# Moving loads and splits in a hybrid decoder step: first FFN, latent stage, attention and tail

## What was changed

It moves work in five places. In the first FFN, the read-back of the kept rows (KEPT_AT) begins four chunks later, one weight split goes ahead of an input sum, the sums of w_down's first step go from the gate half to the up half, and the next gate weights are loaded ahead of the store of those sums. In the latent stage the query's squares and sums go one step sooner, and late latent splits go ahead of the row work of the same step. The key splits of page pairs 0 to 3 are spread over the latent and query stages (before, all stood at attention's start), and the first head's prompt scores are issued in one piece ahead of the page scores. Stream items 10 to 14, and the gathers from page pair 6 on, wait for the first page scores or for a head's exponentials. In the tail, fewer items are split ahead during the output projection, three are split between the norm's mean and its root, and GpSimd's share begins at item 28 and no more at item 20.

```diff
-KEPT_AT = {13 + 2 * t: t for t in range(8)}
+KEPT_AT = {17 + 2 * t: t for t in range(8)}
...
             if self.is_first(st):
                 self.load_down(sp, 0)
+                self.load_weights(sp, st + 1, 0)
             self.store_down(sp, st - 1)
             self.load_down(sp, st)
-            if not self.is_last(st):
+            if not (self.is_first(st) or self.is_last(st)):
                 self.load_weights(sp, st + 1, 0)
...
                 if n >= 4:
-                    if n == 6 and self.is_first(st):
-                        for which in range(4):
-                            self.down_sum(dve, 0, which)
                     self.weight_lo(dve, st, 1, n - 4)
...
             self.block_taken(dve, st, odd, 1, 2)
+            if self.is_first(st):
+                for which in range(4):
+                    self.down_sum(dve, 0, which)
             self.block_taken(dve, st, odd, 1, 3)
...
+                self.weight_lo(dve, 1, 0, 0)
                 self.x_sums(dve, 3)
-                self.weight_lo(dve, 1, 0, 0)
...
     def query_sum(kc):
-        if kc == 5:
+        if kc == 7:
...
-            latent_unit(pe, k, step, query_sum if step == QUERY_STEPS[-1] + 2 else None)
+            latent_unit(pe, k, step, query_sum if step == QUERY_STEPS[-1] + 1 else None)
...
 def latent_act(act, k):
-        if step == QUERY_STEPS[-1] + 1:
+        if step == QUERY_STEPS[-1]:
             act.wait_ge(s["qa_taken"], 3)
             act.activation(k.qa_sq, k.qa, ACT.Square).then_inc(s["qa_square"], 1)
...
+        if step >= k.tiles:
+            if step == tasks + 2:
+                keys_hi(act, k, 0)
+            turned(step - 3)
...
 def latent_dve(dve, k):
+        if step == QUERY_STEPS[-1] + 2:
+            query_norm()
+        if step >= QUERY_STEPS[-1] + 2:
+            if step == tasks + 3:
+                keys_lo(dve, k, 0)
+            lo(step - 4)
         if step == k.tiles:
             dve.wait_ge(s["lat_unit_taken"], k.tiles)
             latent_take(dve, k, step, chain)
-        if step == QUERY_STEPS[-1] + 2:
-            query_norm()
-            lo(step - 4)
         if step <= tasks:
             finish(step - 1)
-        if step >= 4 and step != QUERY_STEPS[-1] + 2:
+        if 4 <= step < QUERY_STEPS[-1] + 2:
             lo(step - 4)
...
-        early = [0, 1, 2, 3, 4, 0, 1, 2]
-        late = [5, 6, 3, 4, 0, 1, 2, 7, 10, 12, 8, 9, 11]
+        early = [0, 1, 2, 3, 4, 0, 1, 2, 3, 4]
+        late = [3, 4, 0, 1, 2, 7, 10, 12, 8, 9, 11, 5, 6]
...
-FIRST_POOL_ITEM = 20
+FIRST_POOL_ITEM = 28
...
-    return (4, 5, 6, 7, 2, 3, 0, 1)[n % 8]
+    return (4, 5, 6, 7, 2, 3, 1, 0)[n % 8]
...
-    if n == 6:
-        pe.wait_ge(s["lat_lo"], latent_tasks(k))
+    if n in (6, 7):
+        pe.wait_ge(s["lat_lo"], latent_tasks(k) - 7 + n)
...
 def query_dve(dve, k):
-        if n == ROTATE_AT + 3:
-            rotary_parts()
+        if n == ROTATE_AT:
+            keys_lo(dve, k, 1)
+        if n in (ROTATE_AT + 3, ROTATE_AT + 5):
+            rotary_parts((n - ROTATE_AT - 3) // 2)
+        if n in (ROTATE_AT + 7, ROTATE_AT + 9):
+            sample_rotary_parts((n - ROTATE_AT - 7) // 2)
...
 def query_act(act, k):
+            keys_hi(act, k, 1)
...
+        if n in (ROTATE_AT + 7, ROTATE_AT + 11):
+            keys_hi(act, k, 2 + (n - ROTATE_AT - 7) // 4)
...
 def keys_hi(act, k, w):
     pair_landed(act, k, w)
-    if w == 1:
-        act.wait_ge(k.s["w_used"], RAW_ITEMS)
...
 def attend_pe(pe, k):
+        if it == 0:
+            scores(it, 2)
         sample(it, 0)
         if 0 <= h < heads:
             fill(h, 1)
-        if it < heads:
+        if 0 < it < heads:
             scores(it, 2)
...
 def attend_act(act, k):
-    for w in range(ROUND_PAIRS[0], ROUND_PAIRS[1]):
-        keys_hi(act, k, w)
...
+        if it == 0:
+            exp(it)
         if it < ROUNDS:
             copy_scores(it)
...
-        if it < heads:
+        if 0 < it < heads:
             exp(it)
...
 def attend_dve(dve, k):
-    for w in range(ROUND_PAIRS[0], ROUND_PAIRS[1]):
+    for w in range(2, ROUND_PAIRS[1]):
         keys_lo(dve, k, w)
...
 def attend_pool(pool, k):
     for w in range(EARLY_PAIRS, PAIRS):
+        if w == ROUND_PAIRS[2]:
+            pool.wait_ge(s["new_score"], 1)
...
 def tail_items(k):
-        ahead = min(AHEAD_ITEMS[0] + max(at - k.heads, 0), AHEAD_ITEMS[1])
+        late = at - (k.heads + k.kc - 1)
+        ahead = AHEAD_ITEMS[0] if late < 0 else min(AHEAD_ITEMS[0] + 2 + late // 2, AHEAD_ITEMS[1])
...
 def tail_sp(sp, k):
     for i in range(10, FIRST_TAIL_ITEM):
+        if i == 10:
+            sp.wait_ge(s["new_score"], 1)
+        if i >= 12:
+            sp.wait_ge(*s.at("exp_done", i - 11))
         stream_load(sp, k, i)
...
 def tail_dve(dve, k):
     def norm(which):
...
+        if which == 0:
+            for i in plan.get(k.heads + k.kc - 1, ()):
+                stream_lo(dve, k, i)
         dve.wait_ge(s["var_root"], which + 1)
...
-        for i in plan.get(at - 1, ()):
+        for i in plan.get(at - 1, ()) if at != k.heads + k.kc else ():
             if not k.stream.by_pool[i]:
                 stream_lo(dve, k, i)
```

More of the change, by code:

```diff
@@ L2078, in latent_act, with turned @@
     s, tasks = k.s, latent_tasks(k)
-    for step in range(tasks + 4):
+    def turned(v):
+        act.wait_ge(s["lat_turned"], v + 1)
+        src, hi, lo = latent_parts(k, v)
+        if v == 0:
+            act.wait_ge(s["lat_pads"], 2)
+        hi_part(act, hi, src).then_inc(s["lat_hi"], 1)
+    for step in range(tasks + 3):
         u = step
         if step == QUERY_STEPS[-1] + 1:
-            act.wait_ge(s["qa_taken"], 3)
-            act.activation(k.qa_sq, k.qa, ACT.Square).then_inc(s["qa_square"], 1)
+            act.wait_ge(s["qa_sum"], 1)
+            act.activation(k.qa_root, k.ps[:, QUERY_BANKS[0], 0:NOWN], ACT.Sqrt, bias=k.rms_eps[:, 0:1],
+                           scale=1.0 / k.q_w).then_inc(s["qa_root"], 1)
+        if step >= k.tiles:
+            if step == tasks + 2:
+                keys_hi(act, k, 0)
+            turned(step - 3)
         if u < tasks:
@@ L2103, in latent_act @@
             hi_part(act, k.v[0:n, 0, value_slot(k, v), :], k.lat_row[0:n, v % 3, 0:k.rank]).then_inc(s["lat_v_hi"], 1)
-        if step == QUERY_STEPS[-1] + 1:
[L2105 to L2114, removed]
+        if step == QUERY_STEPS[-1]:
+            act.wait_ge(s["qa_taken"], 3)
+            act.activation(k.qa_sq, k.qa, ACT.Square).then_inc(s["qa_square"], 1)
+        if 3 <= step < k.tiles:
+            turned(step - 3)
 def latent_dve(dve, k):
@@ L2478, in rotate, with rotary_parts, sample_rotary_parts @@
         dve.tensor_tensor(k.rot, k.rot, k.swapped, ALU.add).then_inc(s["rotated"], 1)
-    def rotary_parts():
-        dve.wait_ge(s["qp_hi"], 6)
[L2483 to L2488, removed]
+    def rotary_parts(par):
+        rows, others = slice(64 * par, 64 * par + 64), slice(64 - 64 * par, 128 - 64 * par)
+        dve.wait_ge(s["qp_hi"], par + 1)
+        lo_part(dve, k.qp[others, :, par, :], k.rot[rows], k.qp[rows, :, par, :]).then_inc(s["qp_lo"], 1)
+    def sample_rotary_parts(par):
+        rows = slice(64 * par, 64 * par + 64)
+        dve.wait_ge(s["qp_hi"], 6)
+        lo_part(dve, k.q_s[0:64, 2, 32 + par:40:2], k.rot[rows, :, P], k.q_s[rows, 2, par:8:2]).then_inc(s["qz"], 1)
     dve.wait_ge(s["lat_unit_done"], latent_tasks(k))
@@ L3003, in attend_dve @@
                 values_lo(dve, k, w)
+        if it == 0:
+            row_max(it)
         if it < ROUNDS:
```

## The computation

```python
# layer 0
h = _pool_mixer(x, hist, pool_w, pool_scale)
x = _layer_norm(ALPHA * x + h, ln_g[0, 0], ln_b[0, 0])
x = _layer_norm(ALPHA * x + (silu(x @ w_gate) * (x @ w_up)) @ w_down, ln_g[0, 1], ln_b[0, 1])
# layer 1
kv = x @ wkv_a
ckv, kpe = _rms_norm(kv[..., :256], kv_norm), _rope(kv[..., 256:], pos)
q = (_rms_norm(x @ wq_a, q_norm) @ wq_b).reshape(bsz, n, 8, 128 + 64)
q_lat, q_pe = einsum('blhn,rhn->blhr', q[..., :128], wkv_b[:, :, :128]), _rope(q[..., 128:], pos)
s = (q_lat . ckv + q_pe . kpe) * SM_SCALE             # over past and new keys, causal
o = softmax(s) . ckv
h = einsum('blhr,rhv->blhv', o, wkv_b[:, :, 128:]).reshape(bsz, n, 1024) @ wo
x = _layer_norm(ALPHA * x + h, ln_g[1, 0], ln_b[1, 0])
x = _layer_norm(ALPHA * x + (silu(x @ w_gate) * (x @ w_up)) @ w_down, ln_g[1, 1], ln_b[1, 1])
```

## The kernel as it stood

| | before |
|---|---|
| median of 3 executions | 1180.27 us (1176.06 to 1181.86) |
| the profiled execution's own time | 1179.86 us |
| its span on the slowest core (core 5) | 1178.0 us |
| spans of cores 0 to 7 | 1163.0, 1158.0, 1168.7, 1160.1, 1173.5, 1178.0, 1164.7, 1168.3 us |
| TensorE busy | 1100.2 us (93%) |
| VectorE, ScalarE, GpSimd busy | 805.8, 449.5, 297.9 us |
| mean granted TensorE clock, core 5 | 0.963 |

### Profiler output for the unedited kernel

One profiled execution on the slowest core, in us unless ns is written; L12 is line 12 of the kernel. 1 busy time (PEld: TensorE's weight loads), 2 busy tenths in 40 slices (PEclk: granted clock), 3 DMA queues, 4 the chain that ended last, 5 costly groups with the idle time before them and its releaser, 6 DMA issues. The chain is left out here.

```text
span 1178.0 us, 18822 instructions; the slowest of 8 cores (1158.0 to 1178.0 us)
## 1 busy us (share of the span) xinstructions
PE 1100.2 (93%) x7606; PEld 1025.2 (87%) x7606; DVE 805.8 (68%) x1274; ACT 449.5 (38%) x690; POOL 297.9 (25%) x278
## 2 busy tenths in 40 slices
PE   7999998999999999999989999999878999699985
PEld 6988998999999999999767887778866898599985
DVE  2898956657656765766645775897655877788873
ACT  2443322223222222323343343333545666455551
POOL 0573113332233323231000000004652200223230
PEclk7999998999999999999989999999979999799988
DMA  8232064475346426635998587402493207388830
GB/s 263 88 143 72 1 188 134 126 206 173 102 138 206 130 84 198 189 95 195 281 317 242 160 254 201 138 19 68 134 308 105 90 1 234 110 268 280 257 123 19
DMA packets 105302, 186.75 MB, mean 159 GB/s; under 512 B 8624, under 2 KB 58184, under 8 KB 102392
## 3 DMA queue, kind: packets, MB, share of 16 engines
q1 hardware_dynamic: 102656, 175.06, 48.4%
q0 software_dynamic: 2560, 10.49, 2.8%
HBM read 147.73 MB, written 38.34 MB: 158 GB/s over the span
## 5 line engine op out<-in xcount | busy, mean ns | idle before, releaser
L213 PE MATMUL ps<-split 128*128 128x262 f32 (+6 forms) x1652 | 515.6, 312 | 16.6 <-DVE split L206 12.6
L215 PE MATMUL ps<-split 128*128 128x262 f32 (+6 forms) x1652 | 511.9, 310 | 0.0
L214 PE MATMUL ps<-split 128*128 128x262 f32 (+6 forms) x1652 | 511.1, 309 | 0.0
L213 PEld LDWEIGHTS ps<-split 128*128 128x128 f32 x1652 | 315.7, 191 | 34.1 <-DVE split L206 14.0
L214 PEld LDWEIGHTS ps<-split 128*128 128x128 f32 x1652 | 315.2, 191 | 12.9
L215 PEld LDWEIGHTS ps<-split 128*128 128x128 f32 x1652 | 314.4, 190 | 13.3
L201 ACT ACTIVATE split<-plain 128x1024 fp32r<-128x1024 f32 (+5 forms) x176 | 173.4, 996 | 321.1 <-PE ps L215 81.9
L206 DVE TENSOR_TENSOR split<-plain,split 128x1024 fp32r<-128x1024 f32 (+4 forms) x175 | 207.2, 1196 | 93.4 <-ACT split L201 92.2
L2351 PE MATMUL ps<-late,late 128*128 128x260 f32 x608 | 155.0, 293 | 9.9 <-DVE late L206 4.6
L2352 PE MATMUL ps<-late,late 128*128 128x260 f32 x608 | 151.6, 290 | 0.0
L206 DVE TENSOR_TENSOR late<-late,late 128x1024 fp32r<-128x1024 f32 (+5 forms) x142 | 118.8, 847 | 23.2 <-ACT late L201 16.0
(11 more groups left out here) (243 smaller groups left out, 1350.5 us busy)
## 6 DMA issues: line engine op xcount, KB each, us to landing
late<-in_stream SPq DMA_DIRECT2D x86, 512.0 KB, 4.8
plain<-h_ops SPq DMA_DIRECT2D x77, 256.0 KB
plain<-w_gate SPq DMA_DIRECT2D x22, 512.0 KB
plain<-w_up SPq DMA_DIRECT2D x22, 512.0 KB
h_ops<-plain SPq DMA_DIRECT2D x11, 1024.0 KB, 10.1
plain<-w_down SPq DMA_DIRECT2D x11, 1024.0 KB
d_ops<-plain SPq DMA_DIRECT2D x11, 1024.0 KB, 11.6
plain<-d_ops SPq DMA_DIRECT2D x44, 256.0 KB
```

The costliest lines, as they stand in the source:

```text
L213: pe.matmul(out, still[0], moving[0], start=start, stop=False)
L214: pe.matmul(out, still[0], moving[1], start=False, stop=False)
L215: return pe.matmul(out, still[1], moving[0], start=False, stop=stop)
```

## A guess before measuring

TensorE, busy 93% of the span, was taken as the bound, with only idle and following half-clock stretches to win. Terms 6 + 3 + 3 + 5 = 17 us took 1180.3 to 1163 us, range 1153 to 1175.

## On the chip

Faster: a run takes 0.95% less time than it did.

The changed kernel takes 1171.5 us (median of 20 executions, 1166.0 to 1251.0) where the kernel before, run beside it, took 1183.57 us. The ratio is 0.9905, with a 95% interval of 0.9881 to 0.9929: about 11 us of 1183.57, where 17 us were forecast.

A forecast was written before the change was run, and what follows sets the result against it.

The forecast's parts named there:

- The first FFN step: First FFN step: w_down sums moved back let splits and next gate load go some 5 us sooner; 6 us.
- the slowest core keeps nearly all: Whole kernel: the other cores have the last three terms too, so the slowest core keeps nearly all of 17 us.
- Latent stage and attention: Latent stage and first page scores: earlier query normalisation and splits, about 3 us; key splits moved earlier, about 3 us.
- latent splits that go a step sooner: Latent stage, 840 to 870 us: query normalisation and splits go a step sooner, worth about 3 us.
- the wait of 3.81 us at the page scores: First page scores: two of four key pairs split during query units, next scores fill the wait; about 3 us.
- The projections: First tail projections: three VectorE splits move into the norm's wait, GpSimd takes none, residuals are not held back; about 5 us.
- The strongest way to slower: First gate units: late loads and postponed splits make VectorE the limit; 17 us given back, 5 more, 1185 us; slower: 0.04.

## Review

### Why the prediction was right in direction and 8.5 us too low

The main cause of the outcome: the time is that of the slowest of eight cores, and in 20 of 22 executions of the changed kernel (27 of 32 before) that is a core whose TensorE is granted a clock of 0.81 for some 160 us in the first FFN steps, for some 140 us in the tail, or both (an 0.81 stretch). Under the early stretch the new first FFN step is worth 0.6 us, at full clock 5.0 us. On cores without a stretch the change takes 17.7 us off the span (1163.6 to 1145.9 us, means over all comparable executions); on the slowest core it takes off 11.8 us (1177.5 to 1165.6 us).

The forecast time, 1163 us, lies 8.5 us below the measured 1171.5 us. 3.3 us of that lie in the kernel before, which took 1183.57 us beside the changed one and 1180.27 us when the forecast was made; the rest is the gain, 12 us by the medians where 17 us were forecast.

Stage by stage, over the eight profiles (the old or the new form of each stage, whatever else was changed; number of cores in brackets; the first step is counted from the 150th to the 300th TensorE product of the first FFN, its end from the 1300th to the latent stage; the four cores of one longer die are left out where their stage is not that of the others):

| stretch | old form | new form | difference | forecast |
|---|---|---|---|---|
| first FFN step, clock 1.0 | 64.2 us (18) | 59.2 us (16) | -5.0 us | -6 us |
| first FFN step, clock 0.81 | 62.8 us (6) | 62.2 us (24) | -0.6 us | -6 us |
| end of the first FFN | 254.1 us (32) | 248.6 us (28) | -5.5 us | none |
| latent stage and attention, quicker die | 144.4 us (12) | 141.4 us (20) | -3.0 us | -6 us |
| latent stage and attention, slower die | 150.7 us (12) | 147.9 us (16) | -2.9 us | -6 us |
| value and output projection | 31.3 us (28) | 26.2 us (32) | -5.1 us | -5 us |
| norm's sums to the first gate product | 8.1 us (28) | 7.5 us (32) | -0.6 us | in the -5 us |

- **The first FFN step: mechanism right, reach wrong.** The prediction said that the w_down sums on VectorE delay the weight splits and so the next load, and that moving them ends TensorE's pause. The trace shows it: the load goes out at 160 instead of 171 us on a core at full clock (some 3 us of it from an earlier start), and the step is 5.0 us shorter. The step of the prediction that failed is the next one, that "the slowest core keeps nearly all". The profile that it read was one in which no core had an 0.81 stretch, and its slowest core was the one with the longest pause. Usually the slowest core has a stretch, and where it is the early one the step gave 0.6 us (62.8 to 62.2 us): the pause was already mostly hidden, since under 0.81 TensorE was idle for only 0.4 to 1.4 of 120 us in the kernel before. With this part alone put back to its old form, the kernel took 0.9842 of the time before (0.9774 to 0.9911), no worse than the whole change (0.9905, 0.9881 to 0.9929). The stretch as such costs both kernels alike: from the 300th to the 1300th product 376.1 us without and 381.0 us with the early one, from the first gate product to the end some 155 us without and 160 us with the late one.
- **The end of the first FFN: not in the sum.** The diff moves the read-back of the kept rows by four chunks, and the prediction gave it no term. It is worth 5.5 us: with this one constant put back, the stage took 254.1 us instead of 248.6 us. The waits of TensorE in the kernel before had shown the place: 3.6 us for ScalarE's copy between 530 and 620 us on core 5.
- **Latent stage and attention: mis-sized, 3 us for 6 us.** The prediction took 3 us for latent splits that go a step sooner and 3 us for the wait of 3.81 us at the page scores. The first came: the latent transposes wait 0.5 us for splits on each core, where they waited 4.0 us. But the query products behind them now wait 3.0 to 4.9 us for latent splits (0.6 to 3.8 us before), and the next head's scores 2.5 us (0.5 to 2.0 us before). And the wait at the page scores, gone now, was not that of every core: 3.5 to 8.0 us in sum on cores 4, 5 and 7, 1.1 to 2.0 us on the other five. The slower die of an execution needs some 6.4 us more than the other in both kernels; what slows it was not tested. Of the paced loads no run isolates the part.
- **The projections: right in mechanism and size.** 5.1 us of 5 forecast, and 0.6 us more on the way to the first gate product. The mechanism is that of the prediction: with the old tail restored, TensorE waited 3.8 us for residuals again, where 0.3 us are left. The Trainium skill's page "SBUF — State Buffer", section "Who interferes with whom", says that a VectorE tensor_tensor with both inputs in SBUF contends with GpSimd's reads. The traces agree: splits of 1.22 us took 3.29 us (kernel before) and 3.42 us (old tail restored) while GpSimd also split, and 1.22 to 1.23 us in the projections of the new tail.
- **The strongest way to slower did not come about.** It was that the postponed splits make VectorE the limit of the first gate units. The time from the first gate product to the end is 155.3 us on cores without a stretch in the tail with the new tail (22 cores), and 155.2 us with the old (18): the postponed splits are caught up without loss.

So 17 us was near what a core without a stretch gained (17.7 us), but in part by luck and from other terms than named: 5.0 + 5.5 + 3.0 + 5.7 = 19.2 us by the stages. Where the early stretch falls, the terms sum to 0.6 + 5.5 + 2.9 + 5.7 = 14.7 us, and to 9.2 us without the 5.5 us that the prediction did not have.

What stays open: cores with two stretches fell by only 9.7 us, 5 us less than the terms give. In part the groups are not alike: 36 of the 40 cores with two stretches before were cores 0 to 3, and 14 of the 40 after. With both kernels beside each other on one chip, the group fell by 12.2 us and the slowest core by 14.8 us (ratio 0.987, 0.983 to 0.991). Cores with at least one stretch were 144 of 256 before (56%) and 120 of 176 after (68%); whether fewer pauses bring more stretches, these numbers do not settle.

### What to carry to other kernels

One profile shows one execution: before summing waits on its slowest core, look whether that core is the usual slowest one, by the clocks and spans of all cores over several executions. A pause of TensorE that waits for data can be worth much less on a core whose clock is low for that stretch (here 0.6 us for 5.0 us), since a slower consumer can hide the same delay. A load moved by a few places in a queue whose DMA engines are full can be worth as much as a rebuilt stage (here 5.5 us beside 5.1 us), so every line of a diff that moves a load gets a term in the sum.

### What the hardware showed unexpectedly

TensorE's granted clock has a third value here, 0.8125. It sets in on both cores of a pair (0 and 1, 2 and 3, 4 and 5, 6 and 7) within 1 us of each other in their own time. The early stretch begins 83 to 87 us after the start and lasts 159 to 163 us in all 30 cores that show it, over seven profiles of six programs. On core 0 of the changed kernel the clock had been 0.5 until 78.5 us and 1.0 for 7.5 us when it fell to 0.81; TensorE was busy for 99% of the stretch and went on being busy after it, at 1.0. Which pairs get it changes from execution to execution: none in the profile of the kernel before, one pair when the same kernel ran again, all four when it ran with the new first FFN step alone. In the tail, 16 cores of these profiles have a stretch of 135 to 142 us, from 995 to 1035 us on, and six cores in two profiles have short ones of 27 to 32 us, from 1122 to 1133 us on.

The Trainium skill, in "TensorE: Matmul & The Clock Gate", section "Seeing it yourself", tells of a peak-current limiter that takes a whole die to 13/16 of the clock once three of its cores run dense products, and holds it as long as the load lasts. The trace agrees on the value, 13/16 being 0.8125. It differs in the rest: here the stretch takes pairs and not the die (cores 0 and 1 of the changed kernel at 0.81, cores 2 and 3 at 0.99 to 1.00 over the same 120 us), and it ends after some 160 us with TensorE still busy. For this chip and kernel the measurement decides.
